# Value products of 64 weight columns, two heads in the halves of one PSUM bank

## The diff under test

A value product now uses 64 weight columns. For each piece, four products take the place of two: head 0's values into partitions 0 to 63 and head 1's into 64 to 127 of one bank (5 or 6, by turns), then the ones with head 0's weights and with head 1's, into the same halves of bank 7. ScalarE takes the logarithm of bank 7 in one instruction of 128x512 where it took two of 64x512, and VectorE multiplies the output bank by the reciprocal in one instruction where it took two. Both heads end with one signal.

```diff
-            for hh in range(2):
-                pt, key, ob = m.PT[t % 4], ("o", l, n, hh), 5 + (2 * n + hh) % 3
-                if key not in opened:
-                    begin(key, ob)
-
-                def pv(vbuf, tile, pcols, ocols):
-                    first = key not in opened
-                    opened.add(key)
-                    vst = vbuf[:, tile, 0:128] if hh == 0 else vbuf[:, tile, 64:192]
-                    return mm(ps[ob][:, ocols], vst, pt[:, hh, pcols], first, False)
...
+            pt = m.PT[t % 4]
+            okey, dkey = ("o", l, n), ("d", l, n)
+            ob = 5 + n % 2
+            if okey not in opened:
+                begin(okey, ob)
+                begin(dkey, 7)
+
+            def pv(vbuf, tile, pcols, ocols):
+
+                first = okey not in opened
+                opened.add(okey)
+                for hh in range(2):
+                    mm(ps[ob][hh * 64:hh * 64 + 64, ocols], vbuf[:, tile, hh * 128:hh * 128 + 64], pt[:, hh, pcols], first, False)
+                for hh in range(2):
+                    ins = mm(ps[7][hh * 64:hh * 64 + 64, ocols], vbuf[:, tile, 64:128], pt[:, hh, pcols], first, False)
+                return ins
...
         def normalise(n):
             if n < 0:
                 return
-            oa = result(("o", l, n, 0))
-            ob = result(("o", l, n, 1))
+            result(("o", l, n))
...
-            act(m.DD[0:64, :], ps[oa][64:128, :], AF.Ln)
-            act(m.DD[64:128, :], ps[ob][0:64, :], AF.Ln).then_inc(sem["lnd"], 1)
-            eng.wait_ge(sem["lnd"], l * 32 + n + 1)
+            act(m.DD, ps[7], AF.Ln).then_inc(sem["evac"][7], 1)
+            eng.wait_ge(sem["evac"][7], v.evac["d", l, n])
             act(m.DD, m.DD, AF.Exp, -1.0).then_inc(sem["dd"], 1)
...
             hp, b = n // 4, n % 4
-            for hh in range(2):
-                r = slice(hh * 64, hh * 64 + 64)
-                bank = result(("o", l, n, hh))
-                tt(m.VY[r, hp, b * 512:(b + 1) * 512], ps[bank][r, :], m.DD[r, :],
-                   ALU.mult).then_inc(sem["evac"][bank], 1)
+            bank = result(("o", l, n))
+            tt(m.VY[:, hp, b * 512:(b + 1) * 512], ps[bank], m.DD, ALU.mult).then_inc(sem["evac"][bank], 1)
```

More of the change, by code:

```diff
@@ new lines, in values @@
+            if kind == "s12":
+                for u in range(2):
+                    pat, q, kprev, kcur, tprev, tcur, ocols = pieces(b)[a + u]
+                    vbuf = m.VL1 if pat else m.VL0[hp % 2]
+                    if kprev is not None:
+                        pv(vbuf, tprev, slice(u * 256, u * 256 + 128), ocols)
+                    ins = pv(vbuf, tcur, slice(u * 256 + 128, u * 256 + 256), ocols)
+            else:
+                for r in range(16):
+                    ins = pv(m.VL2, r, slice(r * 32, (r + 1) * 32), slice(r, 512, 16))
@@ L331, in values @@
+            end(("pv", l, t), ins)
+            v.done[okey] = v.groups
             v.done["oall", l, hp] = v.groups
@@ L597, in weights_of @@
             if t >= 4:
-                eng.wait_ge(sem["pe"], v.done["pv", l, t - 4, 1])
+                eng.wait_ge(sem["pe"], v.done["pv", l, t - 4])
             act(m.PT[t % 4].rearrange("p a c -> p (a c)"), ps2[bank // 2], AF.Exp, 0.125).then_inc(sem["evac"][bank], 1)
@@ L603, in normalise @@
                 return
-            oa = result(("o", l, n, 0))
-            ob = result(("o", l, n, 1))
+            result(("o", l, n))
             if n:
-                k = ("o", l, n - 1, 1)
+                k = ("o", l, n - 1)
                 eng.wait_ge(sem["evac"][v.bank[k]], v.evac[k])
-            act(m.DD[0:64, :], ps[oa][64:128, :], AF.Ln)
-            act(m.DD[64:128, :], ps[ob][0:64, :], AF.Ln).then_inc(sem["lnd"], 1)
-            eng.wait_ge(sem["lnd"], l * 32 + n + 1)
+            act(m.DD, ps[7], AF.Ln).then_inc(sem["evac"][7], 1)
+            eng.wait_ge(sem["evac"][7], v.evac["d", l, n])
             act(m.DD, m.DD, AF.Exp, -1.0).then_inc(sem["dd"], 1)
@@ L632, in scalar_program @@
                 if n == 0:
-                    eng.wait_ge(sem["evac"][v.bank["o", l, 31, 1]], v.evac["o", l, 31, 1])
+                    eng.wait_ge(sem["evac"][v.bank["o", l, 31]], v.evac["o", l, 31])
                 else:
@@ L852, in vector_program @@
                 if n == 0:
-                    o = ("o", l, 31, 1)
+                    o = ("o", l, 31)
                     eng.wait_ge(sem["evac"][v.bank[o]], v.evac[o])
@@ L1083, in build @@
             "pe", "const", "ones", "lnv", "rstd", "ht", "wst", "gvb", "bsr", "vones", "vl1", "vl2", "mk",
-            "masked", "lnd", "dd", "yb", "ssq0", "ssq", "vsum", "vvar", "vln", "vrstd", "vn", "tanh", "ug", "m")}
+            "masked", "dd", "yb", "ssq0", "ssq", "vsum", "vvar", "vln", "vrstd", "vn", "tanh", "ug", "m")}
         for name, n in (("evac", 8), ("w", NSLOT), ("sq", 2), ("xs", 8), ("vst", 6), ("vl0", 2), ("os", 8)):
```

## The program it belongs to

```python
D_MODEL = 1024; BATCH = 8; SEQ = 2048; DEPTH = 4
N_HEADS = 16; HEAD_DIM = 64
DILATED_PATTERNS = ((128, 1), (512, 4), (2048, 16))   # window, dilation
...
# dilated_pattern: q, k, v of one head, keys gathered by stride, blocks of 128
s = einsum('bhrnqd,bhrnkd->bhrnqk', qb, kw) * (Dh ** -0.5)
s = s - slopes * (dist * dilation)
s = where(valid, s, NEG_INF)
p = exp(s - m[..., None])
l = sum(p, axis=-1)
o = einsum('bhrnqk,bhrnkd->bhrnqd', p, vw) / l[..., None]
...
# dilated_attention: the three patterns weighted by their denominators
alphas = [l * exp(m - m_all) for (_, m, l) in outs]
num = sum(a[..., None] * o for a, (o, _, _) in zip(alphas, outs))
o = num / sum(alphas)[..., None]
```

## Where the time went without the edit

| | before |
|---|---|
| time, median of 3 | 3936.57 us (3932.75 to 3940.09) |
| profiled execution: its time | 3941.72 us |
| its span, slowest core | 3940.2 us |
| matmuls on TensorE, busy | 3722.6 us (94% of the span), 31168 instructions |
| weight loads on TensorE, busy | 2217.0 us (56%) |
| VectorE, busy | 1715.1 us (44%) |
| ScalarE, busy | 1680.7 us (43%) |
| mean granted TensorE clock | 0.969 of full speed |

### One profiled run, no edit

The page is one execution under the profiler, slowest core; times in us unless marked ns, Lnnn a source line. Parts: engine busy times, 40 slices in busy tenths (PEclk is TensorE's granted clock), DMA queues, the critical chain, the costliest instruction groups (busy, mean ns, idle before and its releaser), DMA issues.

```text
span 3940.2 us, 80742 instructions; the slowest of 8 cores (3911.1 to 3940.2 us)
## 1 busy us (share of the span) xinstructions
PE 3722.6 (94%) x31168; PEld 2217.0 (56%) x31168; DVE 1715.1 (44%) x2713; ACT 1680.7 (43%) x2573; POOL 184.3 (5%) x216
## 2 busy tenths in 40 slices
PE   5898899999989989999989998999999998999997
PEld 4666645644656664654466665474446666546444
DVE  3355522443545542254345553244343555224435
ACT  3366632521246662432225665252122666415213
POOL 0000000000000000000000000000010000000000
PEclk8999999999999989999999998999999999999999
DMA  5433223223452222322443322222254233232224
GB/s 136 93 74 82 53 33 43 36 29 49 80 111 61 61 63 35 41 33 33 59 105 75 76 61 52 36 38 33 33 66 117 61 75 73 33 43 34 33 33 118
DMA packets 443456, 236.16 MB, mean 60 GB/s; under 512 B 204624, under 2 KB 438480, under 8 KB 443088
## 3 DMA queue, kind: packets, MB, share of 16 engines
q0 software_dynamic: 216448, 109.07, 21.8%
q1 hardware_dynamic: 226640, 121.93, 10.8%
HBM read 306.48 MB, written 33.55 MB: 86 GB/s over the span
## 4 chain that ended last, share of the span: by engine, by line
PE 89%; DMA 7%; DVE 1%; ACT 1%; issue 1%; POOL 0%; SPq 0%; DVEq 0%; ACTq 0%; POOLq 0%
PE ps L170 88%; DMA arena<-vd 5%; DMA arena<-w_in 2%; ACT arena L508 1%; DVE arena L749 1%; PE ps L229 1%; DVE arena L724 0%; DMA arena<-x 0%; PE ps L502 0%; DMA out<-arena 0%; PE ps L402 0%; POOL arena L979 0%; DVE arena L896 0%; DVE arena L773 0%; SPq L984 0%
## 5 line engine op out<-in xcount | busy, mean ns | idle before, releaser
L170 PE MATMUL ps<-arena 128*128 128x512 bf16 (+5 forms) x30880 | 3675.9, 294 | 164.2 <-DMA arena<-vd 70.7
L170 PEld LDWEIGHTS ps<-arena 128*128 128x128 bf16 (+1 forms) x30880 | 2176.6, 111 | 1661.4 <-issue 407.6
L508 ACT ACTIVATE arena<-ps 128x512 bf16<-128x512 f32 (+3 forms) x1760 | 1300.8, 751 | 1987.8 <-PE ps L170 1924.1
L724 DVE TENSOR_TENSOR arena<-ps,arena 128x512 bf16<-128x512 f32 (+3 forms) x800 | 529.4, 673 | 938.4 <-PE ps L170 864.3
L724 DVE TENSOR_TENSOR arena<-arena 128x1024 bf16<-128x1024 bf16 (+2 forms) x1028 | 626.2, 622 | 439.6 <-ACT arena L508 420.7
L798 DVE CAST arena<-ps 128x512 bf16<-128x512 f32 x256 | 177.0, 692 | 523.0 <-PE ps L170 523.0
L508 ACT ACTIVATE arena<-arena 128x512 f32<-128x512 f32 (+4 forms) x528 | 263.5, 533 | 151.9 <-DVE arena L724 126.6
L979 POOL DMA_DIRECT2D arena<-w_in x144 | 126.2, 879 | 2482.6 <-PE ps L170 2378.1
L896 DVE SCALAR_TENSOR_TENSOR arena<-arena,ps 128x512 bf16<-128x512 bf16 x128 | 87.9, 687 | 67.3 <-ACT arena L508 67.3
L749 DVE SCALAR_TENSOR_TENSOR arena<-arena 128x512 bf16<-128x512 f32 (+1 forms) x160 | 107.6, 745 | 14.3 <-ACT arena L508 14.3
L767 DVE CAST arena<-ps 128x512 bf16<-128x512 f32 x64 | 43.8, 689 | 137.7 <-PE ps L170 137.7
(11 more groups left out here) (15 smaller groups left out, 84.0 us busy)
## 6 DMA issues: line engine op xcount, KB each, us to landing
arena<-w_in POOLq DMA_DIRECT2D x144, 512.0 KB, 7.3
arena<-vd SPq DMA_DIRECT2D x96, 768.0 KB, 9.8
vd<-arena SPq DMA_DIRECT2D x128, 192.0 KB, 2.0
arena<-w_o POOLq DMA_DIRECT2D x32, 512.0 KB, 5.7
arena<-x SPq DMA_DIRECT2D x16, 512.0 KB, 13.7
arena<-w_pb POOLq DMA_DIRECT2D x16, 512.0 KB, 5.6
arena<-w_pa POOLq DMA_DIRECT2D x16, 512.0 KB, 6.2
out<-arena SPq DMA_DIRECT2D x16, 512.0 KB, 6.4
```

The costliest lines, as they stand in the source:

```text
L170: return eng.matmul(out, lhsT=lhsT, rhs=rhs, start=start, stop=stop, skip_group_check=True)
L508: return eng.activation(out=out, in_=in_, func=func, scale=scale)
L724: return eng.tensor_tensor(out=out, in0=a, in1=b, op=op)
```

## A guess before measuring

The prediction took TensorE to bound the attention stage, so its time for value products and denominators counts. It summed 3937 + 156 + 180 - 5 = 4268 us and predicted 4265 us, range 4110 to 4470.

## Timing with the edit

The kernel now needs 0.59% more time.

| | before | after |
|---|---|---|
| time, ratio of after to before | | 1.0059 (95% interval 1.0035 to 1.0083), about +23 us |
| profiled execution: its time | 3941.72 us | 3955.36 us |
| its span, slowest core | 3940.2 us (core 3) | 3953.8 us (core 0) |
| mean granted TensorE clock, range over the cores | 0.967 to 0.973 | 0.973 to 0.976 |
| matmuls, busy, on the six cores with all records | 3713.7 to 3722.6 us | 3746.4 to 3752.8 us |

The change cost about 0.6%. Its times ran from 3955.36 to 4089.44 us; in the two slowest executions the cores of one die had a granted clock of 0.93 to 0.96, so the ratio is taken from the others.

A forecast was written before the change was run, and what follows sets the result against it.

The forecast's parts named there:

- the sign: Whole kernel: forecast slower, with chances of 0.93 slower, 0.03 the same and 0.04 faster.
- the two terms that made it slower: Attention value products on TensorE, doubled in count: short products +156 us, long products +180 us.
- a price for each instruction, not for the columns: Short value products: 38 ns each whatever the columns, so twice as many cost about 4096 x 38 ns = +156 us.
- The term of the long products: Long value products, four in place of two: some overlap of the column halves assumed, +180 us.
- no overlap (+370): Long value products: column halves do not overlap at all and each product keeps 98 ns, +370 us.
- the overlap of the score pairs (+143): Long value products: halves overlap like score pairs, 68 ns each, a quadruple 272 ns against 196 ns, +143 us.
- The strongest way to the other side: Value products: both column halves stream at once, long quadruple 152 ns; short ones paired too, near 3850 us; chance faster 0.04.
- The evacuation: VectorE and ScalarE at the banks: half as many 64x512 instructions, off TensorE's path, giving back perhaps 5 us.

## Afterwards

### Why the prediction was wrong

The change made the kernel 0.59% slower (0.35 to 0.83%), about 23 us; the prediction had the sign right and foresaw +328 us (4265 us, at least 4110). The sign was luck: the two terms that made it slower, +156 and +180 us, measured +8 us and nothing, and what did cost time was not in the sum.

**The main cause of the measured loss** is one that the sum did not have: products of 64 weight columns use another layout of the array than the projections beside them, and each change of layout costs about 0.1 us. The change added some 220 of them a core. From a value to the next projection they took 11.0 us more from end to end than before (112 places, 106 ns each in the median), and from a projection to the next short value 11.3 us more (the 96 of 108 places that do not wait for a load, 117 ns each): 22 us. With 648 further changes of this kind added to the kernel after, it took another 57 us (0.09 us each); with the same reordering in the kernel before, where the reordered matmuls all have one layout, the time was 1.0009 of before (0.9983 to 1.0034). With full-width products put back under the new banks and evacuation (head 1's values and head 0's denominators left out), the kernel took 0.9972 of before, so the rest of the change does not cost anything. No run took the 220 changes out and kept the products of 64 columns; their share is read from these steps.

The price stood in the trace of before: from the last score, on 64 rows of the array, to the end of the next projection, on 128, the median is 322 ns, 106 more than the pace of the projections, 228 times a core.

**The failed step: "a price for each instruction, not for the columns".** The prediction took 38 ns for each short product, whatever its width, and twice the count for +156 us. The term measured +8 us (128.3 to 136.0 us from end to end): neighbours on different column halves start 3 to 4 ns apart and share a slot, 32 ns for a pair where one full-width product took 29. With the same products issued head by head, so that neighbours share a half, the short ones went to 248.8 us and the kernel to 4109.83 us.

**The term of the long products**, +180 us, between no overlap (+370) and the overlap of the score pairs (+143), measured nothing: 370.8 to 370.2 us busy. Here the yardstick was wrong. Busy time over count gave 68 ns for each score product, 136 a pair; but blocks of eight score products carry tails and waits, and two dilations are mixed in the mean. By their starts inside a block, score pairs come 56 ns apart at dilation 1 and 119 ns (median) at dilation 4, where a single full-width value product takes 56 and 109 ns. Those starts stood in the trace of before: long products on half of the rows already overlapped fully or nearly so. Only the short scores, the chosen analogue for the short products, gain almost nothing: their pairs come at about 65 ns, where a single full-width product of 32 columns takes 29. Why halves of the rows gain nothing at this size and halves of the columns do stays open.

**The strongest way to the other side**, both halves at once, was what happened, but the 3850 us that the prediction put on it was mis-sized: it gave a quadruple of long products four times 38 ns, 152 ns, while two pairs cost 112 ns at dilation 1 and 218 ns at dilation 4, just as two full products do. Overlap gives back the doubled count, and nothing beyond that.

**The evacuation**, half as many instructions for -5 us, had the right sign and was somewhat small: with full-width products in the new frame the time fell by 11 us (interval 2 to 20). It was not off TensorE's path altogether: the scores' wait for ScalarE fell from 25.7 to 16.9 us. That run does not part the evacuation from the new order of banks.

Added up by the runs: -11 us for the frame and +34 us for the products of 64 columns (21 to 47 by the two intervals, an estimate) make the +23 us. The traces, means of six cores of one execution each, put the second part at +22 us, from the full-width run to the kernel after: +22 us of layout changes, +9 of dearer short pairs, +5 of slower short scores (126.9 to 131.7 us), +3 from scores to long values, -16 because the waits ahead of the first short values, most of them for a load, became shorter, and -1 for all the rest. Why the short scores became slower stays open, and so does the distance between the 22 and the 34 us, which is within the noise.

### What to carry to other kernels

A product of 64 weight columns cost half a slot where its neighbour in program order used the other column half; with 32 of one half in a row a short one cost a whole slot, with 8 in a row part of the gain was left. So let the halves alternate, and expect no gain where the split doubles the count. Count the places where a change makes products of one layout meet those of another, and charge what the trace shows for such a place, about 0.1 us here; put blocks of one layout together. Price a matmul by the distance of starts inside a block, each pattern of access by itself, not by busy time over count, which holds the tails and waits of the blocks and mixes the patterns.

### What the runs showed of the hardware that was not expected

TensorE seems to begin products of the other column half ahead of program order: in the kernel with eight products of one half followed by eight of the other, the second half began while three of the first were still to come, and 32 products took 1.4 us (groups of 8 and 8, dilation 1) between the 1.1 us of alternating halves and the 1.8 us of 32 times 56 ns. The records do not name the half, so this is read from the starts. The Trainium skill, TensorE: Matmul & The Clock Gate, The mechanism, says that matmuls start and end in program order; this reading of the starts does not fit that.

Products of 128 moving columns cost 56 ns at dilation 1, where their output columns lie side by side, and 109 ns at dilation 4, where every fourth column of the bank is written, at full width as well as in pairs. Score pairs show the same step, 56 to 119 ns, though their output lies side by side at dilation 4 too; there the weights and the moving operand are read at every fourth column. No run separated the stride from the rest of what differs there.

The mean granted clock was no lower with twice as many narrower value products: 0.973 to 0.976 over the cores after, 0.967 to 0.973 before.
